# The order of the first projection's tiles, and where the sample's context is fetched and summed

**Profile.** The page is one execution under the profiler, slowest core; times in us unless marked ns, Lnnn a source line. Parts: engine busy times, 40 slices in busy tenths (PEclk is TensorE's granted clock), DMA queues, the critical chain, the costliest instruction groups (busy, mean ns, idle before and its releaser), DMA issues.

```text
span 1868.7 us, 27837 instructions; the slowest of 8 cores (1847.4 to 1868.7 us)
## 1 busy us (share of the span) xinstructions
PE 1654.4 (89%) x10184; PEld 890.6 (48%) x10184; DVE 924.5 (49%) x1782; ACT 598.3 (32%) x896; POOL 69.8 (4%) x118
## 2 busy tenths in 40 slices
PE   1868988768999999998979899979889999999996
PEld 1334544533465555563344444434354646555643
DVE  1344584754454456343565555654443434463455
ACT  2445554745311101115233333425451111111143
POOL 1110000000000000000000000000000000000000
PEclk7889999979999999999989999989989999999998
DMA  9972478053343335240506730333330301042013
GB/s 190 196 196 49 98 179 207 1 172 81 60 77 58 66 57 105 54 91 1 113 12 129 162 146 31 144 75 143 102 57 1 68 1 35 14 80 45 1 74 109
DMA packets 41897, 162.38 MB, mean 87 GB/s; under 512 B 3328, under 2 KB 15360, under 8 KB 27778
## 3 DMA queue, kind: packets, MB, share of 16 engines
q0 software_dynamic: 17568, 112.87, 29.4%
q1 hardware_dynamic: 24196, 47.73, 7.6%
HBM read 214.07 MB, written 27.72 MB: 129 GB/s over the span
## 4 chain that ended last, share of the span: by engine, by line
PE 66%; DVE 10%; ACT 9%; DMA 8%; issue 6%; DVEq 0%; ACTq 0%; SPq 0%; POOL 0%; POOLq 0%
PE PS L824 66%; DMA scr_z<-ZT 2%; DMA Wada<-w_ada 2%; DVE ST L1539 1%; DMA Wgo<-w_out 1%; DVE VNB L1305 1%; DMA Wpw<-w_pw 1%; ACT L1061 1%; DVE X L1308 1%; DVE X L1300 1%; DVE ST L1308 1%; ACT V L1229 1%; DMA scr_b<-BBR 1%; DVE TMh L1308 1%; ACT Hh L1088 1%
## 5 line engine op out<-in xcount | busy, mean ns | idle before, releaser
L824 PE MATMUL PS<-HID,Wd 128*128 128x512 bf16 (+2 forms) x1792 | 323.7, 338 | 15.2 <-DVE HID L1300 12.6
L1219 ACT ACTIVATE SGT<-PS 128x512 f32<-128x512 f32 (+1 forms) x220 | 112.7, 514 | 695.2 <-PE PS L824 662.4
L1308 DVE SCALAR_TENSOR_TENSOR X<-PS,MOD,X 128x512 f32<-128x512 f32 (+3 forms) x488 | 282.9, 630 | 100.4 <-PE PS L824 99.5
L1300 DVE TENSOR_TENSOR HID<-SGT,PS 128x512 bf16<-128x512 f32 (+1 forms) x220 | 127.8, 583 | 404.8 <-PE PS L824 367.5
L824 PEld LDWEIGHTS PS<-HID,Wd 128*128 128x128 bf16 x1792 | 176.0, 99 | 154.8 <-issue 22.6
L824 PE MATMUL PS<-Hf,Wg 128*128 128x512 bf16 (+1 forms) x880 | 177.3, 346 | 25.4 <-ACT Hf L1112 25.1
L824 PE MATMUL PS<-Hf,Wu 128*128 128x512 bf16 (+1 forms) x880 | 173.2, 340 | 0.0
L824 PE MATMUL PS<-Hh,Wu 128*128 128x512 bf16 (+1 forms) x880 | 171.5, 338 | 0.0
L824 PE MATMUL PS<-Hh,Wg 128*128 128x512 bf16 (+1 forms) x880 | 171.5, 338 | 0.0
L824 PE MATMUL PS<-Hc,Wpw 128*128 128x512 bf16 x512 | 121.7, 398 | 21.1 <-ACT Hc L1112 14.5
L824 PEld LDWEIGHTS PS<-Hf,Wg 128*128 128x128 bf16 x880 | 86.5, 99 | 95.0 <-issue 32.4
(11 more groups left out here) (197 smaller groups left out, 1507.6 us busy)
## 6 DMA issues: line engine op xcount, KB each, us to landing
Wada<-w_ada POOLq DMA_DIRECT2D x24, 1024.0 KB, 10.8
Wgu<-scr_wu POOLq DMA_DIRECT2D x12, 1024.0 KB, 6.1
Wgo<-scr_wo POOLq DMA_DIRECT2D x12, 1024.0 KB, 5.6
Wg<-w_gate POOLq DMA_DIRECT2D x10, 1024.0 KB, 12.0
Wu<-w_up POOLq DMA_DIRECT2D x10, 1024.0 KB, 14.6
Wd<-w_down POOLq DMA_DIRECT2D x10, 1024.0 KB, 14.0
X<-xp SPq DMA_DIRECT2D x8, 1024.0 KB, 18.1
Wpw<-w_pw POOLq DMA_DIRECT2D x6, 1024.0 KB, 18.3
```

The costliest lines, as they stand in the source:

```text
L824: ins = pe.engine.matmul(out, lhsT=a, rhs=m, start=(start and i == 0), stop=(stop and i == n - 1))
L1219: a.activation(out=SGT[place][hc % 2][:, 0:n], in_=PS[:, b1, 0:n], func=AF.Silu).then_inc(*ACT.did('sg', l, u, sub, hc))
L1300: return v.tensor_tensor(out=out, in0=in0, in1=in1, op=op)
L1308: return v.scalar_tensor_tensor(out=out, in0=in0, scalar=s, in1=in1, op0=op0, op1=op1)
```

**Timings so far.**

| what | us |
|---|---|
| median of three runs | 1995.07 |
| the three runs | 1995.83, 1881.1, 1995.07 |
| profiled execution, its own time | 1870.25 |
| its span, slowest core (cores: 1847.4 to 1868.7) | 1868.7 |
| TensorE matmul busy in the span | 1654.4 (89%) |
| VectorE busy | 924.5 (49%) |
| ScalarE busy | 598.3 (32%) |
| TensorE busy from 100 to 120, of 20 | 17.15 |
| TensorE busy from 120 to 140, of 20 | 8.22 |
| TensorE busy from 140 to 160, of 20 | 18.20 |

**Computes.**

```python
def conv_module(h, ctx, w_pw1, b_pw1, w_dw, b_dw, ln_g, ln_b, w_pw2, b_pw2):
    # h: (B, T, D); ctx: (B, CONV_CTX, D) previous depthwise-conv inputs
    a = h @ w_pw1 + b_pw1                                   # (B, T, 2D)
    z = a[..., :D_MODEL] * jax.nn.sigmoid(a[..., D_MODEL:])  # GLU -> (B, T, D)
    full = jnp.concatenate([ctx.astype(z.dtype), z], axis=1)  # (B, CTX+T, D)
    y = lax.conv_general_dilated(
        full, w_dw[:, None, :].astype(full.dtype), window_strides=(1,), padding='VALID',
        dimension_numbers=('NWC', 'WIO', 'NWC'), feature_group_count=D_MODEL) + b_dw
    y = jax.nn.silu(layernorm(y, ln_g, ln_b))
    out = y @ w_pw2 + b_pw2
    return out, full[:, -CONV_CTX:, :]
...
        h = modulate(rmsnorm(x, norm_mix_g[i]), sh1, sc1)
...
            out, ctx = conv_module(h, conv_ctx[j], conv_w_pw1[j], conv_b_pw1[j], conv_w_dw[j], conv_b_dw[j],
                                   conv_ln_g[j], conv_ln_b[j], conv_w_pw2[j], conv_b_pw2[j])
```

**Modification.** The first projection now takes all eight steps of tile 0, then all eight of tile 1. Before, it took six of tile 0, four of tile 1, the last two of tile 0 and the last four of tile 1. The fetch of the sample's context moves up, behind the tokens of tile 2, with a wait on SyncE for the third weight piece; its norm, taps, sums, projection, gate and layer norm sums run through the steps of tiles 0 and 1. With that, `staps` stands ahead of the load of tile 3's tokens in GpSimd's queue, and `sred` behind the third step of tile 1 in VectorE's.

```diff
@@ -371,32 +371,29 @@
         ada(0, j, h)
         if k == 1:
             emit(('x', 2))
+            emit(('ctx',))
             emit(('taploads',))
     for _ in n0:
         pass
     halves = [(0, j, h) for j in (2, 3, 4, 5) for h in (0, 1)]
     z0, z1, z2, z3 = [z_tile(t) for t in range(NTI)]
     bg.add(('c', 1), norm(('c', 1)))
-    for n in (0, 2, 3, 2, 3, 3):
+    sg = conv_sample()
+    for n, m in ((0, 1), (2, 1), (3, 1), (2, 1), (3, 1), (3, 0), (0, 0), (0, 0)):
         steps(z0, 1)
         bg.step(n)
+        steps(sg, m)
     bg.finish(('c', 1))
     emit(('x', 3))
-    emit(('ctx',))
-    sg = conv_sample()
-    for j in range(4):
-        steps(z1, 1)
-        steps(sg, 1)
-    steps(z0, 2)
     bg.add(('c', 2), norm(('c', 2)))
     c0 = dw_half(0)
-    for j in range(4):
+    for j, (n, m) in enumerate(((2, 0), (1, 0), (2, 1), (2, 1), (2, 1), (2, 1), (2, 1), (1, 1))):
         steps(z1, 1)
-        steps(sg, 1)
-        bg.step(4)
-        if j == 2:
+        bg.step(n)
+        steps(sg, m)
+        if j == 6:
             steps(c0, 1)
-        if j % 2 == 1:
+        if j in (5, 7):
             ada(*halves.pop(0))
     bg.finish(('c', 2))
     steps(c0, 2)
@@ -1686,6 +1683,7 @@
                 s.dma_start(out=PP[:, :], in_=pp_d[:, :]).then_inc(*C['pp'].landed())
                 s.dma_start(out=XS, in_=xs_d[:, :, :]).then_inc(*C['xs'].landed())
             elif k == 'ctx':
+                sp.wait_ge(*weights(('pw1', 2)))
                 s.dma_start(out=CTXF, in_=scT_d[:, :, :, :]).then_inc(*C['ctx'].landed())
```

**Forecast.** TensorE, 89% busy, was taken to wait on a store and tile 1's norm ahead of the first convolution. 18.3 us of waits less 4 gave 14 us, from the profiled 1870.25 us to 1858 us, between 1840 and 1876.

**Outcome.** Faster: a run takes 0.93% less time than it did.

The kernel after the change took 1866.01 us in the median of 18 runs, the kernel before 1890.63 in 18 runs beside it; the ratio is 0.9907 (95% interval 0.988 to 0.9934), 0.9% faster. In a second comparison it was 0.9932 (0.9908 to 0.9956).

The account below looks back on a forecast made before the run.

Parts of the forecast that it names:

- the 14 us that were forecast: Whole kernel: 18.3 us of TensorE waits removed ahead of the first convolution, less 4 us given back.
- Both holes close, 18.3 us: First projection: TensorE's 6.75 us wait for tile 1's norm and 11.56 us ahead of the first convolution both go.
- The second term of the sum: Ahead of the first convolution: 11.56 us of VectorE's 15.31 us wait for tile 0's late store reach TensorE and go.
- gave back 4 us: Ahead of the first convolution: 4 of the 18 us lost, as tile 1's first half is stored later and its return awaited.
- VectorE stands some 8 us at the sum: Tile 1's steps: context issued near 64 lands near 92, taps end near 100, VectorE meets the sum near 92.
- the 29.3 us of before: Context fetch: 29.3 us and more from issue at 80.45 to taps at 110.22 under a full DMA, assumed again.
- the second hole: TensorE's wait ahead of the first convolution at 138.60, 11.56 us, from VectorE waiting for tile 0's late store; claimed to go.

**Why the prediction was right, and which of its steps were not.**

The time came out inside the range, 1866.01 us for 1858 and 1840 to 1876, and the gain, 0.7% to 0.9% in two comparisons, is the 14 us that were forecast (0.75%). The middle lies 8 us low, 5 of them since it counts from the profiled 1870.25 us; the kernel before took 1875.6 us in the mean of the 15 compared runs of the second comparison.

**The main cause is the order of the tiles.** In the comparison that ran these kernels beside each other, the mean span of the eight cores over the compared runs was 1862.8 us before. With whole tiles alone it was 1854.6, 8.2 us less; with the sample's part alone 1871.4, 8.6 us more; with both 1849.0, 13.8 us less. So the order brings most of the gain; the sample's part without it costs, and on top of it brings 5.6 us more. By ratio: 0.9948 (0.993 to 0.9967), 1.0032 (0.9989 to 1.0075) and 0.9932 (0.9908 to 0.9956). The second interval includes 1, and those of the order alone and of both overlap, so the cost and the last 5.6 us rest on the means. Why the same part costs alone can be read from its trace: in the old order VectorE still waits for the late store, ScalarE then waits 12.5 us for the sample's layer norm on VectorE, and TensorE 15.7 us for the squares of tile 2 that ScalarE makes behind it.

**"Both holes close, 18.3 us": the first nearly, the second only in part.** TensorE's wait for tile 1's norm fell from 6.75 us to 2.67, since tile 0's last two steps now fill it. The store of tile 0's second half went out at 85.8 instead of 113.0, and VectorE's 15.3 us behind it went to none, as forecast (on two cores to 3.3 and 4.4). But TensorE's wait ahead of the first convolution, 11.56 us before, was still 12.69 on a core of the kernel after: another DMA now ends last. In a second profile four cores waited 10.8 to 13.9 us for it, and the other four 5.2 to 8.1 us for VectorE's tap matrices. The first convolution starts only 7 to 8 us earlier (mean 137.6 before, 130.8 and 129.7 in two profiles after). The second term of the sum was the mis-sized one.

**Where it went: to a full DMA, and to VectorE.** The return of tile 1's first half is what the first convolution waits for on most cores. With whole tiles two more steps stand ahead of that half, and it is stored at 107.6 in the mean of the cores, where it was stored at 98.5. Tile 3's 2 MB of tokens load beside it, and the DMA engines were 0.97 to 1.00 busy from 95 to 130 on the eight cores of the second profile. With that load alone put behind tile 1's steps they were 0.81 to 0.93 busy, store and return together took 13.4 us in the mean of the cores where they had taken 21.9 and 22.3 in the two profiles, no core waited for them, and the first convolution started at 124.8 to 126.8 (mean 125.9) on every core, where it had spread from 125.6 to 134.1 (mean 129.7). So of the 18.3 us some 7 to 8 came, and 4 to 5 more come with this load out of the way; TensorE then still waits 5 to 7 us for VectorE's tap matrices. The prediction said that the convolution would wait for this return and gave back 4 us; it put that down to VectorE alone.

**"VectorE stands some 8 us at the sum": the size was right, the place and the price were not.** The context landed 13.5 us after its issue on core 3, where the forecast took the 29.3 us of before; the taps ran from 87.2 to 94.9, and the sum at 100.5 found them done. What held VectorE was the taps themselves: while GpSimd ran them for 7.7 us, one gate on VectorE took 4.4 to 8.3 us on the eight cores and 0.43 elsewhere. With taps for one token of 16 that gate took at most 1.32 us, and yet the first convolution came no earlier (mean 131.1 against 129.7). In these runs the stall lies beside the transfer that ends last; what it costs with that transfer out of the way was not run.

**What the prediction left out.** From the first convolution to the second projection the kernel before took 149.1 us (mean of the cores), the kernel after 144.2 in its second profile, and the sample's part alone 145.0 as well; whole tiles alone stayed at 149.5. Within it TensorE's waits for VectorE's tap matrices fell from 9.6 us to 6.0 (6.1 with the sample's part alone, 9.6 with whole tiles alone), and VectorE has 85.5 us of work there instead of 91.8 (core 5). Of these 6.3 us less, 3.3 are the sample's gate and layer norm; the rest is tap matrices, gates and norms that now fall ahead of the first convolution. The layer norm is not all of it: with whole tiles and only the fetch of the context moved up, its sums still stand among the convolution's steps, and the stretch took 146.3 us with 8.0 of those waits. These 5 us the forecast had not counted, and they stand in for part of what the second hole did not give. So that the total came out right is partly luck: two errors cancel.

**What stays open.** The first profile after showed 149.9 us for this stretch: 141.8 to 146.8 on four cores, 155.3 to 157.3 on the four at a lower granted clock. How much of the 5 us is the sample's layer norm, and why the stretch behind the second projection was 2.9 and 4.3 us shorter in the two profiles after, was not tried.

**What to carry to other kernels.**

When a wait is removed, ask which other transfer was nearly as late: here the store that ended last was replaced by the return of the next one, and 4 to 5 us of the 18 that were forecast went there. A fetch or a load that moves in a list moves in a queue too, and what it then stands in front of or behind, on the same queue and on the same DMA engines, is part of the change's price. A part of a change may cost when it is run alone and pay on top of another: run each alone and both together before crediting either.

**What the runs showed of the hardware.**

A VectorE instruction that runs on data of its own can be held for the length of a GpSimd instruction: the 128x512 float32 gate took 8.27 us on core 0 of the kernel after, beside taps of 7.69 us, and 0.43 to 1.32 us where the taps took 0.67. In the five profiles with these taps beside the gates, the held gate ended 0.28 to 0.31 us after the taps on all 40 cores, although it began anywhere from 0.3 us before them to 3.6 us after their start. The Trainium skill, "SBUF — State Buffer", section "SBUF: two separate sides", says that a VectorE instruction in a two-port mode and a GpSimd instruction take a shared pair of ports as an exclusive lock: whichever starts first has it for its whole instruction, and the other blocks. The trace agrees with the blocking; in which mode the gate ran it does not show. On core 0 the gate's record begins 0.3 us before that of the taps and ends after them, so which was first cannot be read from it.

In one profile of the kernel after, cores 2, 3, 6 and 7 had a granted clock of 0.79 in the mean from 140 to 240 us and the other four 0.91 to 180 and 1.00 from there. Core 3, then core 0:

```profile
140.00:180.00 40.00, 35.66 (x219) 21.03 (x218) 15.87 (x28) 18.20 (x27) 0.53 (x1) 0.79 0.19 38
180.00:240.00 60.00, 57.07 (x392) 32.18 (x391) 34.00 (x63) 29.23 (x51) 2.11 (x4) 0.79 0.51 98
```

```profile
140.00:180.00 40.00, 34.25 (x232) 20.70 (x230) 15.50 (x28) 18.85 (x28) 0.53 (x1) 0.91 0.15 27
180.00:240.00 60.00, 55.93 (x465) 33.21 (x463) 40.77 (x71) 32.35 (x57) 2.64 (x5) 1.00 0.61 117
```

The median matmul of the convolution took 303 ns on core 3 and 272 on core 0. A mean of 0.79 is neither of the levels of 2.4 and 1.2 GHz but lies between them, all through these 100 us. Core 3 took 157.3 us from the first convolution to the second projection, core 0 141.8. I cannot call it a price of this change: a mean clock of at most 0.946 over a run came in 33 of 112 core records of the kernel after in one comparison, in 3 of 56 in the other, and in 15 of 120 of the kernel before. What sets it off was not found.
